# Gated recurrence of a two-layer diffusion backbone on one core: wide exponents by ScalarE, norm and gate inside the outputs stage

## Chip, cores and metric

One NeuronCore of a Trainium2 chip runs the whole program as a single launch. The metric is the device time of one execution in microseconds. Engines are called TensorE (PE, and PEld for its weight loads), VectorE (DVE), ScalarE (ACT), GpSimd (POOL) and SyncE (SP, which issues the DMAs).

## The reference

Two layers of a bidirectional backbone on 1024 latent and 256 context tokens with 1024 features. Each layer projects its tokens to three groups of heads (two attentions and a gated linear recurrence), mixes them, projects back and runs an MLP. The change lies in the recurrence: four heads of 64 keys and 64 values, one pass forwards and one backwards, whose outputs are added, normed per head and gated.

```python
def step(state, inp):
    q_, k_, v_, g_ = inp
    b = jnp.cumsum(g_, axis=-2)
    diff = b[..., :, None, :] - b[..., None, :, :]
    decay = jnp.where(lower_tri, jnp.exp(jnp.where(lower_tri, diff, 0.0)), 0.0)
    scores = jnp.einsum('bhtd,bhsd,bhtsd->bhts', q_, k_, decay)
    o = jnp.einsum('bhts,bhsv->bhtv', scores, v_) + jnp.einsum('bhtd,bhdv->bhtv', q_ * jnp.exp(b), state)
    b_last = b[..., -1:, :]
    new_state = state * jnp.exp(b_last[..., 0, :])[..., None] + jnp.einsum('bhsd,bhsv->bhdv', k_ * jnp.exp(b_last - b), v_)
    return new_state, o
...
def readout(o, gate):
    y = rms_norm(o, out_norm) * jax.nn.silu(gate)
```

## The kernel before

A layer is a row of stages; each engine's program for a stage stands in a block of its own, and all engines meet at its end. The recurrence stands between the input projection and the preparation of the attentions (`prepare`), and has three stages, `states` (L2080), `outputs` (L2175) and `readout` (L2377). Tokens lie along the columns, features along the partitions; `f.cc` holds the running sums of the log gates of 128 tokens a block, in four slots n (two head pairs times two directions), with 129 columns each, `f.z` the keys, `f.cq` the queries, `f.cg` the gates. The blocks are TT = 10 in layer 0 and in `states` of both layers, and 8 in `outputs` and `readout` of layer 1, which needs the latent tokens only.

`states`: for each block VectorE writes the two arguments of the exponents (L2139, L2140), ScalarE takes the exponents (L2104), VectorE multiplies them with the keys (L2152, `kd`), TensorE transposes (L2120) and multiplies with the values (L2128), with a copy by ScalarE between (L2109), and VectorE copies the increments (L2159, `ds`). A chain of 36 steps on VectorE (L2170) then gives the states at the block borders.

`outputs`: within a block the decay between two tokens is split at the middle of the smallest aligned span (of 2h tokens, h = 64, 32, 16, 8, 4, 2, 1: the seven LEVELS) that has both. For each level the first half of each span needs middle minus value, the second half value minus middle. VectorE copies the values of a block (`values`: L2268, L2269), writes the arguments of the two edge decays (`dk`, L2270, L2271), adds the keys of both directions (`ks`, L2273) and writes the second halves, 14 instructions (L2278); GpSimd writes the first halves, seven instructions (L2213), after `values` has signalled. ScalarE takes the exponents of `dk` (L2235) and of all seven levels in one instruction of 3584 columns (L2239). VectorE multiplies them with queries and keys (`decay`, L2291 to L2297). TensorE forms the scores in four rounds of two levels (L2344; the eighth is the diagonal, with `ks`), into three pairs of PSUM banks. ScalarE copies the first round (L2225, L2230), VectorE overwrites by mask with the other three (`merge`, L2309, twelve predicated copies). TensorE multiplies with states and values (`out`, L2356, L2363), ScalarE copies the result over the queries (`copy_out`, L2243).

The order on each engine is written out by hand. In loop b VectorE runs values(b+2), decay(b+1), merge(b); ScalarE runs its merge copies of b, the exponents of b+2, the copy-out of b-1; TensorE runs rounds 0 and 1 of b, out(b-1), rounds 2 and 3 of b. The exponents' tile `X` has three buffers, `val` two. SP issues nothing in these three stages.

`readout`: for each piece (two head pairs by chunks of up to 512 tokens, six in layer 0, four in layer 1) ScalarE squares (L2397), TensorE sums over a head (L2422, with the constant `pair`), VectorE adds epsilon (L2432), ScalarE takes Ln and Exp for the root (L2409, L2411), VectorE refines it in three steps (`newton`, L286 to L290), multiplies gate and root (L2448, L2450), and the product is written as a float16 high part by ScalarE (L2402) and a low part by VectorE (L2438) into `hh`.

Of the kernel before, what the change touches and what calls it, by code (L numbers as in the profile page):

```python
# [2079 lines left out]
def states(nc, e, sem, l, f):  # L2080

    nm = f"st{l}_"
    with ExitStack() as st:
# [6 lines left out]
        s_arg, s_e, s_dec, s_kd, s_tp, s_kt, s_pd, s_ds, s_d, s_z = (sem(nm + x) for x in (  # L2090
            "arg", "exp", "decay", "kd", "transposed", "kt", "increments", "ds", "dve", "zeroed"))
        with nc.Block() as block:
# [6 lines left out]
            def _(act):  # L2099
                nc.scalar.activation(dec[:, :, :], f.cc[:, :, :, BLK], ACT.Exp).then_inc(s_dec, 1)  # L2100
                for b in range(TT + 1):
                    if b < TT:
                        act.wait_ge(s_arg, b + 1)
                        nc.scalar.activation(arg[:, b % 2, :, :], arg[:, b % 2, :, :], ACT.Exp).then_inc(s_e, 1)  # L2104
# [28 lines left out]
            def _(dve):  # L2133
                ch = Chain(s_d)

                def args(b):
                    if b >= 2:
                        dve.wait_ge(s_kd, b - 1)
                    nc.vector.tensor_copy(arg[:, b % 2, 0:2, :], f.cc[:, 0:2, b, 0:BLK])  # L2139
                    nc.vector.tensor_tensor(arg[:, b % 2, 2:4, :],  # L2140
                                            f.cc[:, 2:4, b, BLK:BLK + 1].broadcast_to([P, 2, BLK]),
                                            f.cc[:, 2:4, b, 1:BLK + 1], ALU.subtract).then_inc(s_arg, 1)

                args(0)
                for b in range(TT + 2):
                    if b + 1 < TT:
                        args(b + 1)
# [26 lines left out]

def outputs(nc, e, sem, l, f):  # L2175
# [4 lines left out]
    with ExitStack() as st:  # L2180
# [6 lines left out]
        ks = sb("ks", [P, 4, 2, BLK])  # L2187
        A = sb("A", [P, 2, 2, 2, BLK])

        sc = [[st.enter_context(nc.psum_tensor(f"{nm}sc{i}{j}", [P, 2, 2, BLK], F32)) for j in range(2)] for i in range(3)]  # L2190
        po = [st.enter_context(nc.psum_tensor(f"{nm}po{i}", [P, 2, BLK], F32)) for i in range(2)]
        s_val, s_a1, s_a2, s_e, s_x, s_sc, s_cp, s_A, s_o, s_ov, s_d, s_dk = (sem(nm + x) for x in (
            "val", "first_halves", "second_halves", "exp", "x", "scores", "level_copied", "scores_merged", "o", "o_out",
            "dve", "edge_decay"))

        def half(t, h, which):

            return t.rearrange("p n (s w h) -> p n s w h", w=2, h=h)[:, :, :, which, :]

# [5 lines left out]
        with nc.Block() as block:  # L2205
            @block.gpsimd
            def _(pool):
                for b in range(nb):
# [3 lines left out]
                    for i, h in enumerate(LEVELS):  # L2212
                        last = nc.gpsimd.tensor_tensor(half(X[b % 3][:, :, i, :], h, 0), mid(b, h),  # L2213
                                                       half(val[:, b % 2, :, :], h, 0), ALU.subtract)
# [3 lines left out]
            def _(act):  # L2218
# [14 lines left out]
                def exps(b):  # L2233
                    act.wait_ge(s_dk, b + 1)
                    nc.scalar.activation(dk[:, b % 4, :, :], dk[:, b % 4, :, :], ACT.Exp).then_inc(s_e, 1)  # L2235
                    act.wait_ge(s_a1, b + 1)
                    act.wait_ge(s_a2, b + 1)
                    x = X[b % 3].rearrange("p n l t -> p (n l t)")
                    nc.scalar.activation(x, x, ACT.Exp).then_inc(s_e, 1)  # L2239

                def copy_out(b):
                    act.wait_ge(s_o, b + 1)
                    nc.scalar.activation(f.cq[:, :, b * BLK:(b + 1) * BLK], po[b % 2][:, :, :], ACT.Copy)\  # L2243
                      .then_inc(s_ov, 1)

                exps(0)
                exps(1)
                for b in range(nb):
# [3 lines left out]
                    if b:  # L2252
                        copy_out(b - 1)
                copy_out(nb - 1)

            @block.vector
            def _(dve):
                ch = Chain(s_d)

                def values(b):  # L2260
# [4 lines left out]
                    if b >= 4:  # L2265
                        dve.wait_ge(s_o, b - 3)
                    last_ = f.cc[:, 0:2, b, BLK:BLK + 1].broadcast_to([P, 2, BLK])
                    nc.vector.tensor_copy(val[:, b % 2, 0:2, :], f.cc[:, 0:2, b, 0:BLK])  # L2268
                    ch(nc.vector.tensor_copy(val[:, b % 2, 2:4, :], f.cc[:, 2:4, b, 1:BLK + 1]))  # L2269
                    ch(nc.vector.tensor_tensor(dk[:, b % 4, 0:2, :], last_, f.cc[:, 0:2, b, 0:BLK], ALU.subtract))  # L2270
# [332 lines left out]
```

## Time and profile before

| | |
|---|---|
| three runs | 3924.68, 3925.11, 3928.84 us; median 3925.11 |
| the profiled execution | 3928.18 us; span 3926.4 |
| busy share of the span | TensorE 87%, VectorE 53%, ScalarE 30%, GpSimd 20% |
| mean granted TensorE clock | 0.930 of full speed |
| `states`, layer 0 and 1 | 33.0 and 33.0 us |
| `outputs`, layer 0 and 1 | 159.2 and 131.4 us |
| `readout`, layer 0 and 1 | 28.3 and 23.7 us |

The lengths of the stages are those of the stretches shown below. A timeline row gives the start in us, the length, engine, line, operation, out<-in, shapes and count; equal instructions in a row are merged, and what ended the idle time ahead of them stands in brackets. Instructions of one engine overlap a little, so the spacing of their starts is shorter than one's length. The granted clock has two levels, 1.2 and 2.4 GHz; a stretch's number is the mean share of the upper.

### The profile page before, as it was taken

What the parts mean: (1) busy time and instruction counts of PE and PEld (TensorE: products, weight loads), DVE (VectorE), ACT (ScalarE), POOL (GpSimd) and SP (SyncE); (2) the same over time, 40 slices, a digit from 0 to 9 for tenths busy, and PEclk for the clock granted to TensorE, in tenths of its full rate; (3) what the DMA queues carried; (4) which work ended last, traced back from release to release, by engine and by line L of the source; (5) the groups of instructions that cost most, each with busy time, mean ns of one, the idle gap of its engine ahead of it and who ended that gap; (6) DMA issues with size and microseconds to landing.
All of it is one profiled execution on the core that took longest, in us unless ns stands there. A gap on an engine that the chain in (4) does not pass through costs nothing. (4 is left out here: it accounts for less than half of the span.)

```text
span 3926.4 us, 45544 instructions
## 1 busy us (share of the span) xinstructions
PE 3427.5 (87%) x18753; PEld 1694.9 (43%) x18753; DVE 2073.6 (53%) x3415; ACT 1179.7 (30%) x1608; POOL 771.2 (20%) x386
## 2 busy tenths in 40 slices
PE   4997448699989999999997798457999899999997
PEld 2655432222335555555554554422223374444444
DVE  5783987566535423333336683977665364333334
ACT  3222343244334311111113222333343342112112
POOL 0000830278720000000000000810687300000000
PEclk8999679799999999999999899668899999999999
DMA  5210006100040111111101210033000301111111
GB/s 207 61 37 1 1 34 245 54 11 1 1 134 1 33 43 40 42 43 38 43 27 54 65 37 1 1 120 105 24 1 1 118 6 54 49 54 49 54 49 43
DMA packets 216304, 194.44 MB, mean 50 GB/s; under 512 B 10343, under 2 KB 180386, under 8 KB 216098
## 3 DMA queue, kind: packets, MB, share of 16 engines
q1 hardware_dynamic: 216098, 191.54, 15.5%
q8 instruction: 148, 2.42, 0.3%
q14 instruction: 58, 0.48, 0.0%
HBM read 167.74 MB, written 14.68 MB: 46 GB/s over the span
## 5 line engine op out<-in xcount | busy, mean ns | idle before, releaser
L705 PE MATMUL feed_acc<-feed_aa,feed_w 128*128 128x512 f16 (+1 forms) x3936 | 763.4, 355 | 0.0
L705 PE MATMUL feed_acc<-hh,feed_w 128*128 128x512 f16 (+1 forms) x3936 | 753.8, 354 | 5.2 <-DVE feed_w L987 5.2
L705 PEld LDWEIGHTS feed_acc<-feed_aa,feed_w 128*128 128x128 f16 x3936 | 388.5, 99 | 377.5 <-issue 15.3
L705 PEld LDWEIGHTS feed_acc<-hh,feed_w 128*128 128x128 f16 x3936 | 385.9, 98 | 370.1 <-DVE feed_w L987 5.8
L1906 POOL TENSOR_TENSOR at_accp<-at_accp,at_p 128x1024 f32<-128x1024 f32 x192 | 451.5, 2352 | 82.7 <-ACT at_p L1939 74.0
L341 PE MATMUL in_acc<-hh,in_w 128*128 128x512 f16 (+1 forms) x2088 | 399.3, 354 | 75.8 <-DVE in_w L331 63.4
L1960 DVE TENSOR_REDUCE at_mx<-at_small 128x1 f32<-128x512 f32 (+1 forms) x492 | 316.8, 686 | 256.8 <-PE at_small L2016 254.2
L1939 ACT ACTIVATE at_p<-at_sT 128x1024 f32<-128x1024 f32 x246 | 252.1, 1025 | 365.9 <-PE at_sT L2045 365.9
L341 PEld LDWEIGHTS in_acc<-hh,in_w 128*128 128x128 f16 (+1 forms) x2088 | 207.9, 100 | 265.0 <-DVE in_w L331 63.9
L1046 DVE SCALAR_TENSOR_TENSOR y<-feed_acc,y 128x1280 f32<-128x1280 f32 (+1 forms) x96 | 130.3, 1357 | 331.5 <-PE feed_acc L705 331.5
L1033 DVE TENSOR_TENSOR feed_r<-feed_r 128x1280 f32<-128x1280 f32 (+1 forms) x56 | 76.1, 1359 | 418.9 <-ACT feed_r L840 418.9
L840 ACT ACTIVATE feed_r<-feed_acc 128x1280 f32<-128x1280 f32 (+1 forms) x56 | 63.3, 1130 | 579.2 <-PE feed_acc L705 579.2
L484 POOL MEMSET cc<- 128x40 f32 x2 | 0.3, 172 | 1151.8 <-POOLq L711 1057.6
L705 PE MATMUL feed_acc<-hh,feed_aa 128*128 128x512 f16 (+1 forms) x1152 | 198.4, 330 | 21.9 <-DVE feed_aa L987 21.9
L2344 PE MATMUL ro_sc<-hh 64*128 64x128 f32 x728 | 71.2, 364 | 131.4 <-DVE hh L2297 64.7
L2057 PE MATMUL at_acc<-at_p,av 128*64 128x512 f32 (+1 forms) x672 | 181.2, 620 | 3.2 <-DVE at_o L1979 3.2
L759 ACT ACTIVATE feed_w<-pre 128x1024 f16<-128x1024 f32 x84 | 87.3, 1046 | 261.2 <-PE feed_acc L705 261.2
L2213 POOL TENSOR_TENSOR hh<-cc,ro_val 128x256 f32<-128x256 f32 x91 | 147.6, 1657 | 82.9 <-DVE ro_ks L2273 82.9
L705 PEld LDWEIGHTS feed_acc<-hh,feed_aa 128*128 128x128 f16 x1152 | 113.5, 99 | 113.9 <-DVE feed_aa L987 23.9
L2045 PE MATMUL at_sT<-at_qq,at_kk 128*128 128x512 f16 (+1 forms) x336 | 131.0, 392 | 16.5 <-DMA at_qs<-at_row 16.5
L2045 PE MATMUL at_sT<-at_qs,at_ks 65*128 65x512 f16 (+1 forms) x336 | 130.0, 389 | 0.0
L1974 DVE RECIPROCAL at_o<-at_o 128x128 f32<-128x128 f32 x108 | 98.9, 933 | 58.6 <-ACT at_o L1926 58.6
(282 smaller groups left out, 4132.0 us busy)
## 6 DMA issues: line engine op xcount, KB each, us to landing
pre<-in_w_ff SPq DMA_DIRECT2D x84, 512.0 KB, 4.0
pre_wada<-in_w_ada SPq DMA_DIRECT2D x20, 2048.0 KB, 7.8
feed_stage<-in_w_ff SPq DMA_DIRECT2D x44, 512.0 KB, 3.8
in_stage<-in_w_in SPq DMA_DIRECT2D x36, 512.0 KB, 4.2
set_wada<-in_w_ada SPq DMA_DIRECT2D x4, 2048.0 KB, 15.0
pre<-in_w_out SPq DMA_DIRECT2D x12, 512.0 KB, 5.2
x<-x_scratch SPq DMA_DIRECT2D x3, 2048.0 KB, 9.7
xin<-in_x SPq DMA_DIRECT2D x8, 512.0 KB, 6.6
```

The costliest lines, as they stand in the source:

```text
L341: last = self.nc.tensor.matmul(acc[0:mw, a:a + c], w[:, wh, k, m0:m0 + mw], src[:, sh, k0 + k, a:a + c], start=(k == 0 and wh == 0 and sh ...
L705: last = nc.tensor.matmul(out[:, b:b + cn], w[:, wh, k, m0:m0 + P], src[:, sh, k, a + b:a + b + cn], start=(k == 0 and wh == 0 and sh == 0 ...
L759: nc.scalar.activation(weights(n)[:, 0, :], stage(n), ACT.Copy, scale=WSCALE)\
L1033: nc.vector.tensor_tensor(r[:, 0:ntok], r[:, 0:ntok], r[:, 0:ntok], ALU.mult).then_inc(s_sqd, 1)
L1046: nc.vector.scalar_tensor_tensor(y[:, j, 0:ntok], acc[:, i % 2, 0:ntok], 1.0 / (WSCALE * ASCALE), y[:, j, 0:ntok], ALU.mult, ALU.add)\
L1906: nc.gpsimd.tensor_tensor(to, to, p32[:, i % PRING, :, :], ALU.add).then_inc(s_pacc, 1)
L1939: nc.scalar.activation(p32[:, i % PRING, :, :], sT[i % 2][:, :, :], ACT.Exp).then_inc(s_p, 1)
L1960: nc.vector.reduce_max(mx[:, u, par, qs_[0]:qs_[-1] + 1, c], sm[j % 2][:, 0:w * len(qs_)].rearrange("p (q n) -> p q n", n=w), AX.X)\
L1974: pieces[u] = ch(nc.vector.reciprocal(part, part))
L2045: last = nc.tensor.matmul(sT[i % 2][:, par, c:c + n], k[:, K], q[:, tok:tok + n], start=(j == 0), stop=(j == len(pairs) - 1))
L2057: last = nc.tensor.matmul(acc[u % 2][64 * par:64 * par + 64, c:c + n], value(pr, par, kts[s]), p32[:, i % PRING, par, c:c + n], start=(s = ...
L2213: last = nc.gpsimd.tensor_tensor(half(X[b % 3][:, :, i, :], h, 0), mid(b, h), half(val[:, b % 2, :, :], h, 0), ALU.subtract)
```

## The change

In `states` ScalarE takes the exponents right from `f.cc`: one instruction for the slots that need none subtracted, and two with scale -1 and the block's last value as bias; VectorE's `args` go. In `outputs` the two widest levels (64 and 32) are taken by ScalarE from `f.cc` with the span's middle as bias: 24 instructions a block, 8 of 64 columns and 16 of 32; those with a negative bias read a small table `minus` that is filled once. The edge decays `dk` are three instructions in the same manner. GpSimd and VectorE write arguments of the five narrow levels only, and the exponent over them is one instruction of 2560 columns. `ks` goes: TensorE adds both directions' products with the keys in PSUM. `val` is followed by a wait for itself.

`readout` goes as a stage. ScalarE squares the output where it copied it (`square`), VectorE multiplies it with the gate (`gate`, two blocks later, ahead of `merge`), and TensorE sums the squares over each head by `head_sums` into the free half of the output's PSUM banks (`add`). At the end the sums of all blocks, a few rows of one tile, get epsilon, Ln, Exp and the three refining steps once; TensorE spreads the roots by `head_cast` to each piece, VectorE multiplies, and high and low part are written as before. SP loads the two small tables at the start of `outputs`; the load of `pair` goes.

```diff
         for b in range(TT + 1):
             if b < TT:
-                act.wait_ge(s_arg, b + 1)
-                nc.scalar.activation(arg[:, b % 2, :, :], arg[:, b % 2, :, :], ACT.Exp).then_inc(s_e, 1)
+                if b >= 2:
+                    act.wait_ge(s_kd, b - 1)
+                nc.scalar.activation(arg[:, b % 2, 0:2, :], f.cc[:, 0:2, b, 0:BLK], ACT.Exp)
+                for n in range(2, 4):
+                    ins = nc.scalar.activation(arg[:, b % 2, n, :], f.cc[:, n, b, 1:BLK + 1], ACT.Exp, scale=-1.0,
+                                               bias=f.cc[:, n, b, BLK:BLK + 1])
+                ins.then_inc(s_e, 1)
...
-        def args(b):
-            if b >= 2:
-                dve.wait_ge(s_kd, b - 1)
-            nc.vector.tensor_copy(arg[:, b % 2, 0:2, :], f.cc[:, 0:2, b, 0:BLK])
-            nc.vector.tensor_tensor(arg[:, b % 2, 2:4, :],
-                                    f.cc[:, 2:4, b, BLK:BLK + 1].broadcast_to([P, 2, BLK]),
-                                    f.cc[:, 2:4, b, 1:BLK + 1], ALU.subtract).then_inc(s_arg, 1)
-        args(0)
         for b in range(TT + 2):
-            if b + 1 < TT:
-                args(b + 1)
...
+WIDE = 2
...
+cks = chunks(nb * BLK)
+items = [(t, c) for c in range(len(cks)) for t in range(2)]
+M, RR = len(items), 32 * len(cks)
...
+fine = list(enumerate(LEVELS))[WIDE:]
...
         def exps(b):
-            act.wait_ge(s_dk, b + 1)
-            nc.scalar.activation(dk[:, b % 4, :, :], dk[:, b % 4, :, :], ACT.Exp).then_inc(s_e, 1)
+            if b >= 3:
+                act.wait_ge(s_sc, 4 * (b - 2))
+            x = X[b % 3]
+            for i, h in enumerate(LEVELS[0:WIDE]):
+                for n in range(4):
+                    off = n // 2
+                    for a in range(0, BLK, 2 * h):
+                        nc.scalar.activation(x[:, n, i, a:a + h], f.cc[:, n, b, a + off:a + off + h], ACT.Exp,
+                                             scale=-1.0, bias=f.cc[:, n, b, a + h:a + h + 1])
+                        c = (a + h) // 32 - 1
+                        nc.scalar.activation(x[:, (n + 2) % 4, i, a + h:a + 2 * h],
+                                             f.cc[:, n, b, a + h + off:a + 2 * h + off], ACT.Exp,
+                                             bias=minus[:, n, b, c:c + 1])
+            if b >= 4:
+                act.wait_ge(s_o, b - 3)
+            for n in range(2):
+                nc.scalar.activation(dk[:, b % 4, n, :], f.cc[:, n, b, 0:BLK], ACT.Exp, scale=-1.0,
+                                     bias=f.cc[:, n, b, BLK:BLK + 1])
+            nc.scalar.activation(dk[:, b % 4, 2:4, :], f.cc[:, 2:4, b, 1:BLK + 1], ACT.Exp).then_inc(s_e, 1)
             act.wait_ge(s_a1, b + 1)
             act.wait_ge(s_a2, b + 1)
-            x = X[b % 3].rearrange("p n l t -> p (n l t)")
-            nc.scalar.activation(x, x, ACT.Exp).then_inc(s_e, 1)
-        def copy_out(b):
+            xf = x[:, :, WIDE:NL, :].rearrange("p n l t -> p n (l t)")
+            nc.scalar.activation(xf, xf, ACT.Exp).then_inc(s_e, 1)
+        def square(b):
             act.wait_ge(s_o, b + 1)
-            nc.scalar.activation(f.cq[:, :, b * BLK:(b + 1) * BLK], po[b % 2][:, :, :], ACT.Copy)\
-              .then_inc(s_ov, 1)
+            if b >= 2:
+                act.wait_ge(s_sum, b - 1)
+            nc.scalar.activation(sq[:, b % 2, :, :], po[b % 2][:, :, :], ACT.Square).then_inc(s_sq, 1)
...
+        nc.scalar.activation(minus[:, :, :, :], f.cc[:, :, :, 32:BLK:32], ACT.Copy, scale=-1.0)\
+          .then_inc(s_minus, 1)
...
+                square(b - 1)
+        square(nb - 1)
+        act.wait_ge(s_m, 4 if nb > 8 else 2)
+        nc.scalar.activation(root[0:RR, :], mean[0:RR, :], ACT.Ln).then_inc(s_r, 1)
+        act.wait_ge(s_r, 1)
+        nc.scalar.activation(root[0:RR, :], root[0:RR, :], ACT.Exp, scale=-0.5).then_inc(s_r, 1)
+        for i in range(M):
+            high(i)
...
-            last_ = f.cc[:, 0:2, b, BLK:BLK + 1].broadcast_to([P, 2, BLK])
             nc.vector.tensor_copy(val[:, b % 2, 0:2, :], f.cc[:, 0:2, b, 0:BLK])
-            ch(nc.vector.tensor_copy(val[:, b % 2, 2:4, :], f.cc[:, 2:4, b, 1:BLK + 1]))
-            ch(nc.vector.tensor_tensor(dk[:, b % 4, 0:2, :], last_, f.cc[:, 0:2, b, 0:BLK], ALU.subtract))
-            nc.vector.tensor_copy(dk[:, b % 4, 2:4, :], f.cc[:, 2:4, b, 1:BLK + 1]).then_inc(s_dk, 1)
-            ch.wait(dve)
-            nc.vector.tensor_tensor(ks[:, b % 4, :, :], f.z[:, 0:2, b * BLK:(b + 1) * BLK],
-                                    f.z[:, 2:4, b * BLK:(b + 1) * BLK], ALU.add).then_inc(s_val, 1)
-            for i, h in enumerate(LEVELS):
+            nc.vector.tensor_copy(val[:, b % 2, 2:4, :], f.cc[:, 2:4, b, 1:BLK + 1]).then_inc(s_val, 1)
+            dve.wait_ge(s_val, b + 1)
+            for i, h in fine:
...
+        def gate(b):
+            B = slice(b * BLK, (b + 1) * BLK)
+            dve.wait_ge(s_sq, b + 1)
+            nc.vector.tensor_tensor(f.cq[:, :, B], po[b % 2][:, :, :], f.cg[:, :, B], ALU.mult).then_inc(s_ov, 1)
+            if b >= 2:
+                gate(b - 2)
             merge(b)
+        gate(nb - 2)
+        gate(nb - 1)
+        dve.wait_ge(s_m1, 1)
+        dve.wait_ge(s_sum, nb)
+        by_bank = mean[:, :].rearrange("r (k p n) -> r p k n", p=2, n=BLK)
+        for p in range(2):
+            nc.vector.tensor_scalar(by_bank[0:64, p, :, :], S[p][0:64, :, :], EPS, None, ALU.add).then_inc(s_m, 1)
+            if nb > 8:
+                nc.vector.tensor_scalar(by_bank[64:96, p, 0, :], S[p][64:96, 0, :], EPS, None, ALU.add)\
+                  .then_inc(s_m, 1)
+        dve.wait_ge(s_r, 2)
+        dve.wait_ge(s_a1, nb)
+        newton(nc, dve, Chain(s_n), mean[0:RR, :], root[0:RR, :], tmp[0:RR, :])
+        dve.wait_ge(s_ov, nb)
+        for i, (t, c) in enumerate(items):
+            a, n = cks[c]
+            dve.wait_ge(s_spread, i + 1)
+            nc.vector.tensor_tensor(f.cq[:, t, a:a + n], f.cq[:, t, a:a + n], spread[i][:, 0:n], ALU.mult)\
+              .then_inc(s_u, 1)
+            dve.wait_ge(s_u, i + 1)
+            if i:
+                low(i - 1)
+        low(M - 1)
...
-                            keys = x[R, 2 + pr, i, :] if i < NL else ks[R, b % 4, pr, :]
-                            queries = x[R, pr, i, :] if i < NL else f.cq[R, pr, B]
-                            last = nc.tensor.matmul(to, keys, queries, start=True, stop=True)
+                            if i < NL:
+                                last = nc.tensor.matmul(to, x[R, 2 + pr, i, :], x[R, pr, i, :], start=True,
+                                                        stop=True)
+                                continue
+                            for d in range(2):
+                                last = nc.tensor.matmul(to, f.z[R, 2 * d + pr, B], f.cq[R, pr, B],
+                                                        start=(d == 0), stop=(d == 1))
...
+        def add(b):
+            g = 32 * (b // 4)
+            pe.wait_ge(s_ov, b + 1)
+            for t in range(2):
+                last = nc.tensor.matmul(S[b % 2][g:g + 32, b // 2 % 2, :], head_sums[:, t, :],
+                                        sq[:, b % 2, t, :], start=(t == 0), stop=(t == 1), tile_position=(0, g))
+            last.then_inc(s_sum, 1)
         def out(b):
             if b >= 2:
                 pe.wait_ge(s_ov, b - 1)
+                pe.wait_ge(s_sq, b - 1)
...
+        pe.wait_ge(s_con, 32)
...
+            if b >= 2:
+                add(b - 2)
         out(nb - 1)
-def readout(nc, e, sem, l, f):
...
+        add(nb - 2)
+        add(nb - 1)
+        pe.wait_ge(s_n, 3)
+        pe.wait_ge(s_cp, 6 * nb)
+        for i, (t, c) in enumerate(items):
+            R = slice(32 * c, 32 * c + 32)
+            nc.tensor.matmul(spread[i][:, 0:cks[c][1]], head_cast[R, t, :], root[R, 0:cks[c][1]],
+                             start=True, stop=True).then_inc(s_spread, 1)
...
-readout(nc, e, sem, l, f)
```

## Rows read from the trace of the kernel before

**Rows 1.** Stretches: start:end, length, busy us of each engine (instructions), granted clock, DMA

```profile
357.70:390.70 33.00, 16.84 (x120) 15.08 (x120) 28.89 (x86) 12.23 (x21) 0.35 (x2) 0.86 0.00 1
390.70:549.90 159.20, 79.13 (x880) 70.43 (x880) 143.16 (x480) 58.66 (x90) 118.51 (x70) 0.71 0.00 1
549.90:578.20 28.30, 8.05 (x12) 2.48 (x12) 24.50 (x42) 12.64 (x24) 0.00 (x0) 0.60 0.00 0
...
2451.50:2582.90 131.40, 63.33 (x704) 56.41 (x704) 114.79 (x384) 46.96 (x72) 92.96 (x56) 0.71 0.00 1
2582.90:2606.60 23.70, 7.93 (x8) 2.18 (x8) 18.88 (x28) 9.53 (x16) 0.00 (x0) 0.50 0.00 0
```

**Rows 2.** VectorE's timeline, one middle block of outputs: start, us, instruction

```profile
456.76 0.29 DVE L2268 COPY ro_val<-cc 128x256 f32<-128x256 f32 x1
...
457.17 0.42 DVE L2270 TENSOR_TENSOR ro_dk<-cc 128x256 f32<-128x256 f32 x1
...
458.04 2.91 DVE L2278 TENSOR_TENSOR ro_x<-ro_val,cc 128x128 f32<-128x128 f32 x14
460.87 0.75 DVE L2291 TENSOR_TENSOR ro_dk<-ro_dk,cq 128x256 f32<-128x256 f32 x2
...
466.31 4.82 DVE L2309 COPY_PREDICATED ro_A<-same,ro_sc 128x256 f32<-128x256 uint8 x12
```

**Rows 3.** Timeline of VectorE and GpSimd, start of the outputs stage of layer 0

```profile
406.88 1.89 DVE L2291 TENSOR_TENSOR ro_dk<-ro_dk,cq 128x256 f32<-128x256 f32 x2 [7.81 <-ACT hh L2239]
...
423.11 4.83 DVE L2309 COPY_PREDICATED ro_A<-same,ro_sc 128x256 f32<-128x256 uint8 x12
...
392.21 16.28 POOL L2213 TENSOR_TENSOR hh<-cc,ro_val 128x256 f32<-128x256 f32 x14 [34.16 <-DVE ro_ks L2273]
```

**Rows 4.** GpSimd (timeline; one line's durations), ScalarE and TensorE in the same block

```profile
458.20 12.78 POOL L2213 TENSOR_TENSOR ro_x<-cc,ro_val 128x256 f32<-128x256 f32 x7 [1.63 <-DVE ro_ks L2273]
...
L2213 POOL TENSOR_TENSOR ro_x<-cc,ro_val x35: 622/731/8670, 414.9 to 2531.0; 128x256 f32<-128x256 f32 x35
...
459.83 0.38 ACT L2243 ACTIVATE cq<-ro_po 128x256 f32<-128x256 f32 x1
460.11 0.65 ACT L2225 ACTIVATE ro_A<-ro_sc 128x256 f32<-128x256 f32 x2
460.79 1.16 ACT L2230 ACTIVATE ro_A<-ro_sc 64x128 f32<-64x128 f32 x4
...
471.01 3.19 ACT L2239 ACTIVATE ro_x<-ro_x 128x3584 f32<-128x3584 f32 x1 [8.41 <-POOL ro_x L2213]
...
468.02 3.79 PE L2344 MATMUL ro_sc<-hh 64*128 64x128 f32 x32 [4.86 <-DVE ro_A L2309]
```

**Rows 5.** Activations with a bias column: groups (count, busy us, mean ns), a stretch

```profile
L628 ACT ACTIVATE hh<-y,mod 128x512 f16<-128x512 f32 x40 | 28.0, 718 | 18.3 <-DVE y L604 18.2
...
L628 ACT ACTIVATE hh<-y,mod 128x256 f16<-128x256 f32 x32 | 15.4, 504 | 14.5 <-DVE y L604 14.5
...
1287.61 1.31 ACT L628 ACTIVATE hh<-y,mod 128x256 f16<-128x256 f32 x3 [1.93 <-DVE y L604]
```

**Rows 6.** VectorE's timeline, one block of the states stage of layer 0

```profile
369.88 0.68 DVE L2152 TENSOR_TENSOR st_kd<-st_arg,z 128x512 f32<-128x512 f32 x1
...
371.50 0.30 DVE L2139 COPY st_arg<-cc 128x256 f32<-128x256 f32 x1
...
372.05 0.68 DVE L2152 TENSOR_TENSOR st_kd<-st_arg,z 128x512 f32<-128x512 f32 x1
```

**Rows 7.** Readout of layer 0: TensorE's timeline, two VectorE groups (busy, mean ns)

```profile
550.60 1.98 PE L2422 MATMUL rd_ss<-rd_sq,pair 128*128 128x512 f32 x4 [1.40 <-ACT rd_sq L2397]
...
558.65 2.07 PE L2422 MATMUL rd_ss<-rd_sq,pair 128*128 128x512 f32 x2 [3.81 <-ACT rd_sq L2397]
...
L288 DVE TENSOR_TENSOR rd_t<-rd_t,rd_r 128x512 f32<-128x512 f32 x4 | 2.8, 691 | 0.1
...
L2432 DVE TENSOR_SCALAR rd_m<-rd_ss 128x256 f32<-128x256 f32 x2 | 0.8, 422 | 0.0
```

## Prediction before the run

> **What bounds the kernel now.** I read the page first, for the engines' shares of the span: TensorE leads there, and the chain of waits ends in the MLP's products. That is an average over the projections and the MLP, so it says nothing of the recurrence. The view that does is the table of stretches. In the outputs stage of both layers VectorE is busy nine tenths of the time while TensorE has half, GpSimd three quarters and ScalarE a third; in the readout behind it VectorE is busy for 24.50 of 28.30 us, later 18.88 of 23.70 [rows 1]. Nothing of the next stage starts before these two end, so what VectorE loses there comes off the end of the kernel.
>
> Then the timeline of one block of the outputs stage. VectorE starts its merge at 466.31 and the first merge of the layer at 423.11, three blocks earlier: 14.40 us a block [rows 2, 3]. Its instructions touch one another: val, dk and ks from 456.76, second halves from 458.04, decay from 460.87 to 466.31 (5.44), merge to 471.13. VectorE is the bound of every middle block. ScalarE has 8.4 us idle in it, waiting for GpSimd [rows 4]. GpSimd needs 0.62 us at the least for one subtraction and 0.73 in the median, but the first of each seven takes 8.67: it starts at 458.20 and ends only after VectorE has passed to the merge [rows 4]. The seven together end at 470.98, 4.67 after the merge began. GpSimd therefore works only under the merge, and its seventh level ends just in time: exponents run 471.01 to 474.20, and VectorE wants them at about 475.28 (471.16 plus the 4.12 that it needs from 456.76 to 460.87). So GpSimd's two saved levels are worth nothing in a middle block by themselves; there is 1.1 us of slack already.
>
> **The change, part by part.** T is the start of a merge.
>
> Middle block, VectorE. Gone: the two dk instructions and ks (457.17 to 458.04, 0.87), four of the fourteen second halves (2.83 for 14, so 0.81) [rows 2]. Added: a wait of the val copies on themselves (0.13: the merge, which waits for itself after each two, has its 12 in 4.82, 0.40 apart, against 0.33 for the two products of decay; 0.07 x 2), and gate, one 128x256 product (0.36, near the 0.33 of those). That gives 14.40 - 1.68 + 0.13 + 0.36 = 13.21, and 12.85 in the steps that have no gate yet.
>
> Middle block, ScalarE. It gets 24 small exponents (8 of 64 columns, 16 of 32) with a column of the tile as bias. No such instruction stands in the trace. Nearest are the activations with a bias column: 718 ns at 512 columns, 504 at 256, a slope of 0.836 ns and 290 at zero; three of 256 in a row take 1.31, one each 0.40, so 0.10 overlaps [rows 5]. Extended to 64 and 32 columns this is 0.25 and 0.22 a piece, 5.6 for the 24. Upper bound: each costs as much as the 256-column one in a row, 0.40, 9.7 in all. Lower: the 0.836 ns a column alone, 0.9 in all. I take 5.6, since two rows give both slope and offset. The Trainium skill, page "ScalarE: Activation LUTs", section "Rules for kernel authors", speaks against the change: it wants about 0.3 us for each ACTIVATE with such a bias, plus its columns, as budget. By that the 24 would be an estimated 8.1 and ScalarE's sum below 13.5, 0.3 over VectorE's; with 14 steps and the fills some 9 us less would be gained, 3872. No row of this trace has 32 columns with a bias.
> The rest: dk in three instructions 0.93 (0.30 for each of the two with bias, 0.33 for the plain one), exponents of five levels 3.19 x 5/7 = 2.3, copies for the merge 1.9 (460.11 to 461.95), square in place of copy-out 0.3, the spacing of 459.83 to 460.11 [rows 4]. Sum 11.0 of 13.21: VectorE still binds, with 2.2 us left.
> Order: GpSimd's five end at about T + 3.5 (0.56 for the first once the merge has begun, 458.20 + 8.67 - 466.31; the six behind it now take 4.1, four of them some 2.9), the exponents at T + 5.9, VectorE wants them at T + 4.85 + 2.55 = T + 7.4. ScalarE's next merge copies are done at T + 8.1, and VectorE's next merge comes at T + 13.2. TensorE gets four more 64x128 score products and two short sums; they fall into its idle time, 4.86 us of it in one piece before the scores of the next block [rows 4], so they cost nothing. If ScalarE's cover is gone, its sum becomes the step.
>
> Steps. Layer 0 has T0 to T7 as seven middle steps, 100.8 us now; new 12.85 x 7 + 0.36 x 6 = 92.1: 8.7 gained. Layer 1 has five, 72.0; new 12.85 x 5 + 0.36 x 4 = 65.7: 6.3. The step after has no new values; there exponents decide: now T + 4.70 + 3.22 + 5.44 = 13.4, new T + 5.9 + 5.44 + 0.36 = 11.7: 1.7 in each layer. The last step waits for TensorE and ScalarE and stays.
>
> Fill. From the stage's start (390.7) to the first merge 32.4 us [rows 3]. GpSimd is locked out until two sets of values are through, then needs 14 subtractions to 408.49; decay starts at 406.88 and its first two products take 1.89 instead of 0.75, held by GpSimd. New: values 2 x 2.55 = 5.1, five subtractions to 8.5, exponents to 10.9 (ScalarE's 24 are done at 7.0), decay 5.44 and 0.8 of the same holding to 17.2, third values to 19.8; second exponents 10.9 + 5.6 + 0.93 + 2.34 = 19.8; decay to 25.3. Gain 7.0 a layer.
>
> States. Per block VectorE spends 2.17, of which the two arguments are 0.55 [rows 6]. Without them 1.62 for VectorE. TensorE's 16.84 us of the stage are 1.7 for each of ten blocks [rows 1], some of it at the lower clock level; ScalarE's 12.23 are 1.2, and about 0.3 for two more instructions. With three engines that close I take 1.70, between VectorE's 1.62 alone and the 2.17 of now, near the former since nothing else is as long. Six steps 12.5 to 10.2, and 1.0 where the pipeline fills: 3.3 a layer (2.0 if the step is 1.9, 4.3 if it is 1.6).
>
> Readout. Now 28.3 and 23.7 us [rows 1]: for each piece two activations, three Newton steps, two products and a subtraction, one behind the other. New, from the start of the last square: square 0.4, gate 0.45, sum on TensorE 0.5, mean 1.35 in layer 0 (four instructions, price 422 ns at 256) and 0.8 in layer 1 (two), Ln and Exp 1.3 (each 0.60: 0.38 at 256 columns [rows 4] and 256 more at 0.836 ns; and the hand-over), Newton 3 x 0.73 = 2.2 [rows 7]: 6.2 and 5.7, nothing beside them. Then six (four) spreading products, each followed by product, high and low part. VectorE needs 1.34 for a piece of 512 (two instructions of 0.69, one of them waited for), 0.8 for 256; a 512-column product of two passes takes 0.99 at the upper clock level and 2.07 for a single one at the lower [rows 7]; the granted clock is 0.60 and 0.50 in the two old readouts [rows 1]. TensorE will have idled some 5 us ahead of the spread; it had idled 3.8 before the product of 2.07, so I let it start at the lower level. All at the lower 10.3 (9.3), all at the upper 8.2 (6.6); I take 9.5 and 8.3. That is 15.7 and 14.0, plus 0.3 to the next stage, against 0.65 + 28.3 and 0.65 + 23.7 (copy-out and the boundary that goes): 13.0 and 10.0 gained.
>
> Small, at nothing: the two new tables come on SP's queue, which has nothing else then, and their first reader is TensorE, 17 us into the stage; the `pair` load that goes was one of several under the setup.
>
> Sum: layer 0 3.3 + 7.0 + 8.7 + 1.7 + 13.0 = 33.7; layer 1 3.3 + 7.0 + 6.3 + 1.7 + 10.0 = 28.3; together 62. The profiled execution took 3928.2, so 3866 for it; the median of the three runs stands 3.1 lower: 3863.
>
> **Rivals.**
> ScalarE binds. If small exponents do not overlap, [rows 5] give 0.34 and 0.32, 7.8 for the 24; ScalarE then needs 13.2 a step, equal to VectorE, and the fill loses 2.1 a layer: 3868. At 0.40 each the step is 15.1 and the fill gains 3 instead of 7: 14 steps take 211 against 199.6 now, and only tail and states pay: about 3908. For it: no row has so few columns with a bias. Against: slope and offset are of two rows that agree with the overlap of a third. Chance 0.18, mostly near 3870.
>
> Slower. One mechanism: each small exponent pays the whole 0.50 of the 256-column row and waits for the one before, 0.53. ScalarE's step is then 18.2, 14 steps take 255, the fill 38 instead of 32.4; 55 + 11 lost against 30 gained in states and readout: about 3961. It decides from 0.45 us per instruction on. Against it, plain activations of 128 columns, in the merge copies, come every 0.29 [rows 4]. Chance 0.03.
>
> The tail does not shrink as it should: its links are single instructions with nothing beside them, and if each hands over later, or TensorE stays at the lower level and the six products bind, half of the 23 is left: 3875. Chance 0.12.
>
> **How the numbers follow.** The forecast has 0.67, and its own range is 3856 to 3870 (tail at the upper level and states at 1.6: 67 gained; tail at the lower, states at 1.9: 55). The range reaches over the tail rival and the near part of the ScalarE one, and a little below for work whose cover I priced carefully: 3850 to 3886. Faster by over 0.2% (8 us, about what a measurement of this kernel can tell from no change) holds in all cases but the slower one and the far edge of the ScalarE one: 0.95; same 0.02; slower 0.03.
>
> **What would show it.** Right: merges 13.2 apart with VectorE's instructions touching, small exponents spaced 0.22 to 0.25, ScalarE idle some 2 us a block, first merge 25 us into the stage, kd products about 1.7 apart, next stage some 16 us after the last square. Wrong: VectorE waiting for exponents before decay in every block, or for merge copies; small exponents spaced over 0.3; TensorE's spread longer than 9 us.

## The result and the profile after

The changed kernel takes 3898.36 us (median of 4 runs, 3896.1 to 3901.72) beside 3926.98 for the kernel before (4 runs): ratio 0.9927, interval 0.991 to 0.9944. It is 28.6 us faster; 62 were forecast. The profiled execution took 3896.1.

The table of stretches of after (start:end, length, busy us of PE, PEld, DVE, ACT, POOL with instructions, granted clock, DMA): states, outputs up to the last square, the rest to the next stage.

```profile
356.20:385.40 29.20, 16.81 (x120) 15.21 (x120) 23.22 (x66) 15.00 (x41) 0.34 (x2) 0.85 0.00 1
385.40:545.70 160.30, 89.30 (x993) 78.41 (x994) 156.90 (x419) 106.53 (x350) 39.16 (x51) 0.72 0.01 2
545.70:562.90 17.20, 4.92 (x20) 2.17 (x19) 10.74 (x20) 4.99 (x9) 0.00 (x1) 0.65 0.00 0
```

Against [rows 1], `states` went from 33.00 to 29.20 and the old readout of 28.30 became a tail of 17.20. But the outputs stage, in which VectorE has fewer instructions (419 for 480), is 160.30 long where it was 159.20. VectorE's timeline of after shows where (start, us, instruction): a middle block, and the merges on either side.

```profile
412.79 4.81 DVE L2354 COPY_PREDICATED ro_A<-same,ro_sc 128x256 f32<-128x256 uint8 x12
...
449.33 0.28 DVE L2318 COPY ro_val<-cc 128x256 f32<-128x256 f32 x1
449.65 4.87 DVE L2323 TENSOR_TENSOR ro_x<-ro_val,cc 128x128 f32<-128x128 f32 x10
454.45 0.74 DVE L2336 TENSOR_TENSOR ro_dk<-ro_dk,cq 128x256 f32<-128x256 f32 x2
...
459.89 0.41 DVE L2363 TENSOR_TENSOR cq<-ro_po,cg 128x256 f32<-128x256 f32 x1
460.22 4.79 DVE L2354 COPY_PREDICATED ro_A<-same,ro_sc 128x256 f32<-128x256 uint8 x12
...
523.88 4.79 DVE L2354 COPY_PREDICATED ro_A<-same,ro_sc 128x256 f32<-128x256 uint8 x12
534.48 4.81 DVE L2354 COPY_PREDICATED ro_A<-same,ro_sc 128x256 f32<-128x256 uint8 x12
```

Ten second halves take 4.87 us where fourteen took 2.91 [rows 2]. The step is (523.88 - 412.79) / 7 = 15.87, not 14.40 as before and not 13.21 as forecast. The timelines of GpSimd and ScalarE in the same block of after tell the rest (in brackets the idle time before, and who ended it):

```profile
449.70 3.87 POOL L2232 TENSOR_TENSOR ro_x<-cc,ro_val 128x256 f32<-128x256 f32 x5 [12.04 <-DVE ro_val L2318]
```

```profile
448.13 0.66 ACT L2244 ACTIVATE ro_A<-ro_sc 128x256 f32<-128x256 f32 x2 [5.09 <-PE ro_sc L2427]
...
450.00 0.35 ACT L2262 ACTIVATE ro_x<-cc 128x64 f32<-128x64 f32 x1
450.26 0.33 ACT L2265 ACTIVATE ro_x<-cc,ro_minus 128x64 f32<-128x64 f32 x1
...
454.89 0.31 ACT L2262 ACTIVATE ro_x<-cc 128x32 f32<-128x32 f32 x1
455.10 0.31 ACT L2265 ACTIVATE ro_x<-cc,ro_minus 128x32 f32<-128x32 f32 x1
455.32 0.68 ACT L2271 ACTIVATE ro_dk<-cc 128x128 f32<-128x128 f32 x2
```

GpSimd starts 0.05 us behind the start of VectorE's second halves and works beside them; before, its first subtraction lasted 8.67 us and ended under the merge [rows 4]. Of the same instructions of after, the shortest, the median and the longest (ns):

```profile
L2323 DVE TENSOR_TENSOR ro_x<-ro_val,cc x10: 278/514/933, 449.7 to 454.2; 128x128 f32<-128x128 f32 x10
L2232 POOL TENSOR_TENSOR ro_x<-cc,ro_val x5: 714/779/896, 449.7 to 452.7; 128x256 f32<-128x256 f32 x5
```

Read one by one, five of VectorE's ten take 0.73 to 0.93 us instead of 0.28, each about as long as one GpSimd instruction: the two take turns. ScalarE is not the bound: it idles 5.1 us a block.

### The profile page after: what moved, and what is told of

It is laid out like the page before. It is cut to its first block and busy times, and to the rows that moved or that the text cites. A ratio compares the mean times of both kernels' runs of the same rounds, so it can differ in the third digit from the quotient of the medians.

```text
span 3894.3 us, 46249 instructions
## 1 busy us (share of the span) xinstructions
PE 3433.0 (88%) x18969; PEld 1705.1 (44%) x18969; DVE 2062.9 (53%) x3229; ACT 1258.3 (32%) x2092; POOL 630.2 (16%) x352
## 5 line engine op out<-in xcount | busy, mean ns | idle before, releaser
L408 DVE RECIPROCAL in_t<-in_t 128x640 f32<-128x640 f32 (+1 forms) x32 | 126.5, 3953 | 1.1
```

The costliest lines, as they stand in the source:

```text
L408: ch(nc.vector.reciprocal(sg, sg))
```

## The experiments

Two theories at first. Theory 1: the second halves are stretched because GpSimd now works beside them, and what lets it in is VectorE's new wait, a stop in a row of instructions that touched one another before. Theory 2: the small exponents on ScalarE, which run at the same time, slow VectorE. The quoted texts name the finer rivals of each run. T is the start of a merge, T0 that of a layer's first.

**e2: the kernel before, with a wait of its own.**

```diff
                     nc.vector.tensor_tensor(ks[:, b % 4, :, :], ...).then_inc(s_val, 1)
+                    dve.wait_ge(s_val, b + 1)
                     for i, h in enumerate(LEVELS):
```

> The kernel before with one line more: VectorE waits for its own signal of the values before the second halves, as the changed kernel does. No small exponents, no gate, the old readout. Theory 1: GpSimd's seven subtractions run between the second halves, these stretch from 2.8 us to about 6.5, the middle step goes from 14.40 to about 18, and the kernel takes about 3975 us. Theory 2: the step grows by the wait alone, 0.1 us, and the time stays at 3928.

3968.47 us, ratio 1.0106 (1.0092 to 1.012): slower by 41. Timelines of VectorE and GpSimd in e2:

```profile
444.31 4.81 DVE L2310 COPY_PREDICATED ro_A<-same,ro_sc 128x256 f32<-128x256 uint8 x12
450.56 6.51 DVE L2279 TENSOR_TENSOR hh<-ro_val,cc 128x128 f32<-128x128 f32 x14
462.42 4.80 DVE L2310 COPY_PREDICATED ro_A<-same,ro_sc 128x256 f32<-128x256 uint8 x12
...
450.60 5.10 POOL L2213 TENSOR_TENSOR hh<-cc,ro_val 128x256 f32<-128x256 f32 x7 [13.01 <-DVE ro_ks L2273]
```

One wait, without any small exponent, brings the effect: fourteen second halves take 6.51 instead of 2.91 and the step is 18.11. Theory 2 is not needed, and e5 below, which keeps the small exponents, rules it out.

**e1, e3: GpSimd woken later.** In e1 (after) GpSimd waits for VectorE's first second half, which comes behind the stop; e3 adds a stop behind the second halves.

```diff
-                    pool.wait_ge(s_val, b + 1)
+                    pool.wait_ge(s_go, b + 1)
...
+                            if i == WIDE and d == 0:
+                                last.then_inc(s_go, 1)
```

> The changed kernel, but GpSimd is woken by the first of VectorE's ten second halves instead of by the copies of the values; VectorE still waits for those copies itself. Theory 1 (the wait of VectorE on itself leaves it idle at the moment in which GpSimd is woken, GpSimd gets in first, and the two then take turns): GpSimd's first instruction lasts until the merge again, the ten second halves take 2.0 us instead of 4.9, the middle step falls from 15.92 to 13.2, and the kernel takes about 3860 us. Theory 2 (the 24 small exponents of ScalarE, which run in the same stretch, slow VectorE down): the step stays at 15.9 and the time at 3898.

> As the first kernel (GpSimd woken by the first second half), but VectorE waits for itself once more behind the last second half, ahead of decay. Theory 1: GpSimd, locked out till then, gets in at that wait; the second halves take 2.0 us, but decay is stretched by about 2.8, the step is about 16, the time about 3897. Theory 3 (the two hold each other up only because they write halves of the same tile at the same time): decay works on another tile, so the step is 13.3 and the time about 3863.

e1: 3901.1, ratio 0.9932 (0.992 to 0.9944), no gain on after; step 15.95. This is the value that theory 2 had forecast, but VectorE and GpSimd in e1 show another reason:

```profile
451.27 4.89 DVE L2324 TENSOR_TENSOR ro_x<-ro_val,cc 128x128 f32<-128x128 f32 x10
...
451.65 3.77 POOL L2233 TENSOR_TENSOR ro_x<-cc,ro_val 128x256 f32<-128x256 f32 x5 [12.18 <-DVE ro_x L2324]
```

GpSimd starts at 451.65 while VectorE runs without a gap, and turns follow all the same. So GpSimd need not ask in the stop itself, and theory 1 in the form of this run's text is wrong. e3 took 3900.89; GpSimd was done before the added stop, so it could not tell anything.

**e4: the states' part alone**, on the kernel before (arguments by ScalarE, VectorE's `args` gone).

> The kernel before with the changed states stage alone. All theories: each states stage takes 29.2 us instead of 33.0, as in the changed kernel, the middle step of outputs stays at 14.40, and the kernel takes 7.6 us less, about 3920.

3920.8 (10 runs), ratio 0.9983 (0.9974 to 0.9993): 6.6 us less, where 7.6 were expected here and 2 x 3.3 in the prediction; the step stays at 14.40.

**e5: GpSimd kept to the merge.** From the third block on it waits for the end of the decay.

```diff
                     pool.wait_ge(s_val, b + 1)
+                    if b >= 2:
+                        pool.wait_ge(s_x, b)
```

> The changed kernel, but from the third block on GpSimd also waits for the end of decay of the block two before its own, so that it starts when VectorE goes on to gate and merge, where it ran in the kernel before. If what was lost is GpSimd's running beside VectorE's products in SBUF, whoever lets it in: the second halves take 2.0 us, the middle step is 13.2, the kernel takes about 3862 us. If the step had another cause (ScalarE's small exponents, the gate, TensorE's added products), it stays near 15.9 and 3898.

3864.73 (4 runs), ratio 0.9836 (0.9821 to 0.9851): 33.6 faster than after. VectorE and GpSimd in e5:

```profile
412.86 4.85 DVE L2356 COPY_PREDICATED ro_A<-same,ro_sc 128x256 f32<-128x256 uint8 x12
...
444.30 2.11 DVE L2325 TENSOR_TENSOR ro_x<-ro_val,cc 128x128 f32<-128x128 f32 x10
452.10 4.82 DVE L2356 COPY_PREDICATED ro_A<-same,ro_sc 128x256 f32<-128x256 uint8 x12
...
504.87 4.82 DVE L2356 COPY_PREDICATED ro_A<-same,ro_sc 128x256 f32<-128x256 uint8 x12
...
451.98 3.57 POOL L2234 TENSOR_TENSOR ro_x<-cc,ro_val 128x256 f32<-128x256 f32 x5 [9.64 <-issue]
```

Second halves are back at 2.11, the merge beside which GpSimd now works is not longer than before, and T0 to T7 is 92.01 us; the forecast had 92.1. In layer 1 five steps take 65.64; the forecast had 65.7. The overlap is the whole loss of the middle blocks.

**e7: e5 without the value copies.** VectorE and GpSimd read the cumulated decays where they lie, the copies and their wait go, and GpSimd has ten half-size subtractions.

```diff
-                    nc.vector.tensor_copy(val[:, b % 2, 0:2, :], f.cc[:, 0:2, b, 0:BLK])
-                    nc.vector.tensor_copy(val[:, b % 2, 2:4, :], f.cc[:, 2:4, b, 1:BLK + 1]).then_inc(s_val, 1)
-                    dve.wait_ge(s_val, b + 1)
...
-                                                           half(val[:, b % 2, n, :], h, 1), mid(b, h)[:, n],
+                                                           half(f.cc[:, n, b, d:d + BLK], h, 1), mid(b, h)[:, n],
```

> The kernel of e5 without the copies of the values: VectorE and GpSimd read the running sums where they lie, GpSimd in two instructions a level (ten of half the size), VectorE without a wait for itself. The step loses the copies and the wait, 0.53: 12.7 us, 14 steps and the fills 9 us under e5, about 3853, if GpSimd's ten still fit under the merge (4.8 us).

3855.24 (4 runs), ratio 0.9812 (0.9798 to 0.9827): the best version, 43 us below after.

**What shuts GpSimd out?** Why GpSimd was shut out before was now the question. e6 (after) puts one spare product, ks without its use, between copies and wait, and wakes GpSimd by it, so that nothing stops directly ahead of the second halves.

```diff
+                    nc.vector.tensor_tensor(root[...], f.z[:, 0:2, ...], f.z[:, 2:4, ...], ALU.add).then_inc(s_spare, 1)
                     dve.wait_ge(s_val, b + 1)
```

> The changed kernel with one product more on VectorE between the copies of the values and the wait for them (the sum of keys that the kernel before had there; its result is not used), and GpSimd woken by that product, as before. VectorE then never stands still between copies and merge. Theory 1a (only a stop of VectorE behind the copies lets GpSimd in; without one it is kept out for the whole row of instructions): GpSimd's first instruction lasts until the merge, the second halves take 2.0 us, the step is 13.5, the time about 3867. Theory 4 (five levels instead of seven, or the narrower first level, let GpSimd in): they still take turns, the step is 16.2, the time about 3902.

3897.72, nearer the value of theory 4, but its trace holds both cases in one program, the first in the fill and the second in all middle blocks:

```profile
405.21 2.10 DVE L2328 TENSOR_TENSOR ro_x<-ro_val,cc 128x128 f32<-128x128 f32 x10
418.40 4.88 DVE L2328 TENSOR_TENSOR hh<-ro_val,cc 128x128 f32<-128x128 f32 x10
...
405.37 10.80 POOL L2233 TENSOR_TENSOR ro_x<-cc,ro_val 128x256 f32<-128x256 f32 x5 [3.39 <-DVE ro_root L2322]
418.56 3.76 POOL L2233 TENSOR_TENSOR hh<-cc,ro_val 128x256 f32<-128x256 f32 x5 [2.39 <-DVE ro_root L2322]
```

Both times GpSimd asks 0.16 us behind the first second half. Shape, order and moment were tried next, in single runs (the kernel before lies between 3924 and 3934 in such runs): e8 and e9 are the kernel before with GpSimd's or VectorE's two widest levels put last (`list(enumerate(LEVELS))[2:] + list(enumerate(LEVELS))[:2]`), e10 is e6 with GpSimd's levels reversed (`fine[::-1]`).

> The kernel before, with one change: GpSimd takes its seven levels in the order 16, 8, 4, 2, 1, 64, 32 instead of 64 first; VectorE's order is unchanged. The trace of the filler kernel shows one and the same program with GpSimd shut out for the whole row of VectorE's products in one block (its first subtraction 7.89 us, start 47 ns ahead of VectorE's next instruction) and taking turns in others (0.64 us, 38 to 43 ns ahead). Theory 'shape': the kernel before shuts GpSimd out (8.67 us, 8 of 8 blocks, 38 to 50 ns ahead) because its first subtraction is that of the widest level; with width 16 first GpSimd takes turns, VectorE's second halves go from 2.9 to some 6.5 us, the step from 14.4 to about 18 and the time to about 3968. Theory 'moment': only the moment at which it asks decides, which this edit leaves alone: first subtraction still 8.67 us, step 14.4, time 3925.

> The kernel before, with one change: VectorE takes its second halves in the order 16, 8, 4, 2, 1, 64, 32; GpSimd's order is unchanged. If the shape of VectorE's instructions at the moment GpSimd asks decides, GpSimd takes turns here: second halves 6.5 us, step about 18, time about 3968. If it is GpSimd's own first subtraction or the moment alone, nothing changes: 8.67 us, 14.4, 3925.

> The kernel after with the filler product, and GpSimd's five levels in the order 1, 2, 4, 8, 16. Its first subtraction now has a longer second input row, 0.84 us by itself instead of 0.62. Theory 'shape': what GpSimd asks for first decides; the mix of locked-out and turn-taking blocks (two of ten locked out in the filler kernel) becomes one or the other for all blocks: 3867 if locked out everywhere, 3900 if turns everywhere. Theory 'moment': a mix stays, with GpSimd's start 45 ns or more ahead of VectorE's next instruction in the locked-out blocks and less in the others; time near 3898.

3931.24, 3928.99 (the kernel before beside them: 3927.59) and 3897.71. In e9 GpSimd is shut out in every middle block; e10 mixes as e6 did. In e8 one block of all takes turns, between merges at 465.76 and 483.78, a step of 18.02 instead of 14.4: that one block costs 3.6 us; the time by itself (3931.24 beside 3927.59) lies within the spread of such runs. Shape and order don't decide. Nor do the nanoseconds by which GpSimd leads VectorE's next instruction: 37 to 51 where e9 shuts it out, 38 to 41 where e1 takes turns.

**e11, e12: a wait, or a stop?** e11 puts a wait that is already met on the second halves of the kernel before; e12 moves e6's wait, which does stop, ahead of the spare product.

```diff
                     nc.vector.tensor_tensor(ks[:, b % 4, :, :], ...).then_inc(s_val, 1)
+                    dve.wait_ge(s_dk, b + 1)
```

> The kernel before, with one wait more: VectorE's first second half of each block waits for the dk copy, which is done 0.25 us earlier, so the wait is met and the row should not stop (first second half still 0.33 us behind the ks sum). Theory 'stop': GpSimd gets its turns because VectorE's row stops ahead of it; here nothing stops, so GpSimd stays shut out (first subtraction 8.67 us), step 14.4, time 3927. Theory 'wait': an instruction that carries a wait, met or not, opens the row to GpSimd (it would explain the filler kernel, whose first second half carries a met wait and which took turns in all seven middle blocks): second halves 6.5 us, step 18.0, time about 3968.

> The filler kernel with VectorE's wait for its copies moved ahead of the filler product, so that filler and second halves run back to back and only the filler carries a wait, as ks does in the kernel before; GpSimd is still woken by the filler. Theory 'wait': with no wait on the second halves GpSimd is shut out, second halves 2.1 us, step about 13.6, time about 3868. Theory 'stop' (a stop anywhere in the row ahead opens it): turns remain, second halves 4.9, step 16.3, time about 3900.

e11 3932.21 beside 3924.31, first subtraction 8.66 to 8.67 us in every middle block: shut out. e12 3903.07: turns in every block. Not a wait but a stop matters, and it may lie some way ahead. In e6 the last stop, behind the merge, is 0.9 us before GpSimd's request; in the kernel before, with dk and ks between, 1.45. e13 and e14 lengthen e6's unbroken row by cutting the spare product into 8 or 16; e15 gives the kernel before a stop ahead of ks.

```diff
+                    for g in range(0, BLK, 16):
+                        last = nc.vector.tensor_tensor(spare[:, :, g:g + 16], ...)
+                    last.then_inc(s_spare, 1)
```

```diff
                     ch.wait(dve)
+                    dve.wait_ge(s_dk, b + 1)
                     nc.vector.tensor_tensor(ks[:, b % 4, :, :], ...)
```

> The filler kernel with its one spare product of 256 columns cut into eight of 32 columns (from the spacings 0.335 us at 256 columns and 0.202 at 128, about 0.10 each, 0.83 together), GpSimd woken by the last. Theory 'recent stop': GpSimd gets turns only where VectorE's row has stopped within about the last microsecond; in the filler kernel that was 0.9 us (the stop ahead of the copies, behind the merge), in the kernel before 1.45 us, and there it is shut out. Here it is 1.4 us: shut out in most or all blocks, second halves 2.1 us, step 14.0, time about 3878. If turns stay in all middle blocks, time since the stop is not what decides: second halves 4.9, step 16.7, time about 3906.

> The same with sixteen spare products of 16 columns (about 0.085 each, 1.4 together): 2.0 us from the last stop to GpSimd's request. Theory 'recent stop': shut out in every block, second halves 2.1 us, step 14.6, time about 3887. Otherwise turns: step 17.2, time about 3914.

> The kernel before, with a wait of VectorE for its own dk copy ahead of the ks sum, so that the row stops about 0.1 us there, 0.5 us ahead of GpSimd's request, and runs unbroken from then on. Theory 'recent stop': GpSimd takes turns in every block, second halves 6.5 us, step 18.1, time about 3970. If only a stop between the waking instruction and the first second half opens the row: shut out as before, step 14.5, time about 3929.

3879.22, 3887.41 and 3974.95 beside 3930.32: all three as the theory of the recent stop had them. The kernel with eight spare products is some 18 us faster than that with one, though it does more. VectorE and GpSimd in e13, then in e15:

```profile
444.88 0.30 DVE L2320 COPY ro_val<-cc 128x256 f32<-128x256 f32 x1
445.09 0.29 DVE L2321 COPY ro_val<-cc 128x256 f32<-128x256 f32 x1
445.29 0.90 DVE L2324 TENSOR_TENSOR ro_root<-z 128x32 f32<-128x32 f32 x8
446.11 2.10 DVE L2331 TENSOR_TENSOR ro_x<-ro_val,cc 128x128 f32<-128x128 f32 x10
...
446.27 10.82 POOL L2233 TENSOR_TENSOR ro_x<-cc,ro_val 128x256 f32<-128x256 f32 x5 [3.10 <-DVE ro_root L2324]
```

```profile
450.81 0.29 DVE L2271 COPY ro_dk<-cc 128x256 f32<-128x256 f32 x1
451.20 0.43 DVE L2274 TENSOR_TENSOR ro_ks<-z 128x256 f32<-128x256 f32 x1
451.55 6.53 DVE L2279 TENSOR_TENSOR hh<-ro_val,cc 128x128 f32<-128x128 f32 x14
...
451.71 5.01 POOL L2213 TENSOR_TENSOR hh<-cc,ro_val 128x256 f32<-128x256 f32 x7 [13.20 <-DVE ro_ks L2274]
```

In e15 the stop is the 0.10 us between 451.10, the end of the dk copy, and 451.20. Over all 226 first requests that GpSimd makes while VectorE runs, in thirteen kernels (before, after, e1, e2, e6 and e8 to e15):

| unbroken VectorE row at the request | where | turns | shut out |
|---|---|---|---|
| 0.04 to 0.51 us | after, e1, e2, e12, e15 | 90 | 0 |
| 0.91 to 1.25 | e6, e10 | 28 | 0 |
| 1.39 to 2.3 | before, e8, e9, e11, e13, e14 | 1 | 83 |
| 6.7 and over | fills of before, e6, e8 to e11, e13, e14 | 0 | 24 |

The time since the stop is not the only measure that parts the two. Turns came in rows of at most four VectorE instructions up to the request, at most two of them TENSOR_TENSOR; apart from the one block of e8, all rows of six or more, with three or more TENSOR_TENSOR, shut GpSimd out. No run separates the time from these counts.

## Why the prediction was wrong

Layer 0 by the forecast's steps, in us gained (T8 is the start of the ninth merge, 537.34 before):

| step | forecast | measured | from |
|---|---|---|---|
| states | 3.3 | 3.8 | 33.0 to 29.2 |
| fill | 7.0 | 5.0 | 32.4 to 27.4 (385.4 to 412.79) |
| T0 to T7 | 8.7 | -10.3 | 100.8 to 111.1 |
| step after | 1.7 | 2.9 | 13.45 to 10.60 |
| T8 to the next stage | 13.0 | 12.5 | 40.9 to 28.4 |

In layer 1 T0 to T5 went from 72.0 to 79.3 (2461.95 to 2541.21) where 65.7 was forecast. The two middle stretches miss by 19.0 and 13.6, together 32.6. That is about the whole miss: the forecast of 62 was too high by 33.4 by the medians, and by 29.9 by the two traced executions, which lie 32.1 apart. The other steps miss both ways and nearly cancel.

**The step that failed** is the order in the middle block: "GpSimd therefore works only under the merge". I read the 8.67 us of [rows 4] as a property of the two engines and carried it over. It depended on VectorE's row, which had run 1.45 us without a stop when GpSimd asked. The change takes dk and ks out of that row and puts a wait in their place; I priced that wait at its stop alone, 0.13, and asked who waits behind it, but not who gets in. As a stop it was priced well: in after the first second half starts 0.32 behind the last copy, where the copies are 0.21 apart, so 0.11. The opening that it makes costs 4.87 - 2.11 (e5) = 2.8 a block. [rows 3] had the warning: the decay's first two products take 1.89 there instead of 0.75, beside GpSimd, right behind a stop. I used it in the fill and not in the middle blocks.

**Right by its own steps.** The terms of VectorE's block were sized well: with the overlap gone (e5) seven steps take 92.01. The gate took 0.33 (459.89 to 460.22). ScalarE: 24 small exponents take 450.00 to 455.32, 5.3 us against 5.6 forecast (its two rows, worked out again, give 5.4), spaced 0.24 and 0.21, so the rivals in which ScalarE binds fell, the slower one too. The 3908 of one of them leaves out the 3 us that it grants each fill; with them it is 3901, close to the time measured. That is chance, since ScalarE did not bind. The budget of the Trainium skill's page "ScalarE: Activation LUTs", section "Rules for kernel authors", by which the 24 would be an estimated 8.1, is over the trace's 5.3. States step by 1.63 (kd products at 367.92 and 369.55), nearer VectorE's own 1.62 than the 1.70 taken.

**Sizes that were off.** The fill missed 2 us to the same turns, in the first three blocks; in e5, where only the third block's values are free of them, it is 24.5 (388.4 to 412.86; forecast 25.3). The step after gained more than forecast because GpSimd, taking turns, was done earlier; in e5 that step is 11.68 (504.87 to 516.55), as forecast (11.7). The tail of layer 0, 16.0 forecast, takes 17.2: 6.7 up to the spread (545.70 to 552.38) for 6.2, and 10.2 from there (to 562.6) for the 9.5 taken. Timeline of after:

```profile
551.64 0.69 DVE L290 SCALAR_TENSOR_TENSOR ro_root<-ro_val,ro_root 96x512 f32<-96x512 f32 x1
552.38 3.79 PE L2481 MATMUL ro_sc<-ro_root,ro_head_cast 32*128 32x512 f32 x12 [5.16 <-DVE ro_root L290]
554.58 0.69 DVE L2400 TENSOR_TENSOR cq<-cq,ro_sc 128x512 f32<-128x512 f32 x1 [2.26 <-PE ro_sc L2481]
556.26 0.69 DVE L2400 TENSOR_TENSOR cq<-cq,ro_sc 128x512 f32<-128x512 f32 x1 [0.99 <-PE ro_sc L2481]
557.59 0.68 DVE L2400 TENSOR_TENSOR cq<-cq,ro_sc 128x512 f32<-128x512 f32 x1
```

The first product reaches VectorE 2.2 us after TensorE begins; from the third on they come 1.3 apart, VectorE's own pace. The spread starts at the lower clock, as assumed, and stays there (granted clock 0.50 from 552.38 to 558.0). Even so the 10.2 agrees with the sum's 10.3 for that case by luck: that sum went by 2.07 on TensorE for a piece of 512, but TensorE is done with all six pieces after 3.79 us. The tail misses by 1.2 in layer 0 and by 0.5 in layer 1 (14.8 for 14.3, 2563.04 to 2577.82), not by the half of the 23 us by which the rival on the tail would have shown itself.

## What to carry to other kernels

Where GpSimd and VectorE both read and write SBUF, an order in the trace of before ("it only gets to work later") can rest on VectorE's row having had no recent stop; a change that removes filler work or adds a wait can undo it, and then VectorE pays (here 2.8 us a block). Tie GpSimd's start by a semaphore to a stretch in which VectorE does something that doesn't collide (here the merge, which reads score tiles: e5, 33.6 us). And price a new wait twice: the time that it stops, and what another engine does once it is let in.

## What the runs showed of the hardware that was not expected

GpSimd, asking for 128x256 subtractions of two SBUF tiles while VectorE runs 128x128 subtractions of two SBUF tiles, is either shut out until VectorE stops or passes to the merge (up to 8.7 us, over some thirty instructions) or gets one instruction for each of VectorE's at once (0.62 to 1.02 beside 0.71 to 0.95 in the middle blocks). A gap of 0.03 us in VectorE's row is stop enough (after, e2). GpSimd got turns in all 118 requests made up to 1.25 us after VectorE's last stop, and was shut out in 107 of 108 made from 1.39 us on. The Trainium skill's page "SBUF — State Buffer", section "SBUF: two separate sides", has the two engines share a pair of ports under an exclusive lock, held by whoever starts first for the whole instruction. The turns agree with that. The shutting out does not: by that sentence GpSimd would wait for one instruction of VectorE, and in the trace of before it waits for some thirty (8.67 us). What in the chip tells a long row from a short one, whether it goes by time or by count, and why one block of e8 took turns at 1.44 us, no run shows.
